# Attention scores and outputs of two kv heads on halves of the TensorE array

**Profiler page.** The page is one execution under the profiler, slowest core; times in us unless marked ns, Lnnn a source line. Parts: engine busy times, 40 slices in busy tenths (PEclk is TensorE's granted clock), DMA queues, the critical chain, the costliest instruction groups (busy, mean ns, idle before and its releaser), DMA issues.

```text
span 273.3 us, 5092 instructions; the slowest of 8 cores (270.1 to 273.5 us)
## 1 busy us (share of the span) xinstructions
PE 257.9 (94%) x2052; PEld 248.4 (91%) x2052; DVE 155.7 (57%) x392; ACT 80.0 (29%) x137; POOL 11.6 (4%) x25
## 2 busy tenths in 40 slices
PE   0699999889999999999999999999999999999994
PEld 0499999889999999899999999999999999999992
DVE  0647426394213761142123248888888888888883
ACT  1327530531410442111111164341234133214310
POOL 1000000511200000000000210000000000000000
PEclk9999999979999999999999999999999999999999
DMA  6999999899987698778999999999999999993002
GB/s 118 350 308 324 315 345 317 278 302 346 300 246 247 192 277 243 252 232 273 296 320 325 335 320 325 309 316 337 323 327 340 322 293 338 330 329 144 0 0 77
DMA packets 18438, 74.95 MB, mean 274 GB/s; under 512 B 1392, under 2 KB 1648, under 8 KB 18160
## 3 DMA queue, kind: packets, MB, share of 16 engines
q1 hardware_dynamic: 18416, 74.64, 85.4%
HBM read 74.11 MB, written 0.52 MB: 273 GB/s over the span
## 4 chain that ended last, share of the span: by engine, by line
PE 82%; DMA 11%; DVE 3%; POOL 2%; ACT 1%; issue 1%; SPq 0%; DVEq 0%; POOLq 0%
PE psum L776 63%; PE psum L921 10%; DMA ring<-in_w_svv 8%; PE psum L828 6%; DMA ring<-in_w_kq 3%; POOL split_lo L384 2%; PE psum L858 1%; DVE split_lo L531 1%; ACT split_hi L424 1%; DVE scratch L763 0%; PE psum L842 0%; PE psum L870 0%; PE psum L788 0%; DVE scratch L596 0%; DVE scratch L595 0%
## 5 line engine op out<-in xcount | busy, mean ns | idle before, releaser
L776 PEld LDWEIGHTS psum<-scratch,ring 128*128 128x128 f32 x704 | 81.9, 190 | 1.7
L776 PE MATMUL psum<-scratch,ring 128*128 128x130 f32 x704 | 82.2, 274 | 0.0
L776 PE MATMUL psum<-h,ring 128*128 128x130 f32 (+1 forms) x640 | 76.0, 275 | 0.3 <-issue 0.3
L776 PEld LDWEIGHTS psum<-h,ring 128*128 128x128 f32 x640 | 73.8, 191 | 0.5 <-issue 0.4
L531 DVE TENSOR_TENSOR split_lo<-ring,split_hi 128x2048 fp32r<-128x2048 f32 (+1 forms) x13 | 29.2, 2256 | 4.5 <-ACT split_hi L424 4.5
L424 ACT ACTIVATE split_hi<-ring 128x2048 fp32r<-128x2048 f32 (+1 forms) x14 | 25.6, 1838 | 5.6 <-DMA ring<-in_w_svv 5.6
L430 ACT ACTIVATE scratch<-psum,const_sb 128x130 f32<-128x130 f32 x24 | 8.7, 368 | 53.9 <-PE psum L776 53.9
L701 DVE TENSOR_TENSOR scratch<-psum,scratch 128x130 f32<-128x130 f32 x16 | 4.7, 294 | 31.7 <-PE psum L776 31.3
L776 PE MATMUL psum<-ring 128*128 128x130 f32 (+1 forms) x80 | 13.7, 338 | 9.5 <-DMA ring<-in_w_kq 9.5
L514 ACT ACTIVATE parts_hi<-scratch 128x128 fp32r<-128x128 f32 x22 | 6.8, 310 | 52.4 <-DVE scratch L755 52.4
L776 PEld LDWEIGHTS psum<-ring 128*128 128x128 f32 x80 | 12.2, 215 | 10.7 <-DMA ring<-in_w_kq 9.5
(11 more groups left out here) (125 smaller groups left out, 258.8 us busy)
## 6 DMA issues: line engine op xcount, KB each, us to landing
ring<-in_w_up SPq DMA_DIRECT2D x22, 1024.0 KB, 11.2
ring<-in_w_down SPq DMA_DIRECT2D x11, 1024.0 KB, 12.6
ring<-in_w_a SPq DMA_DIRECT2D x6, 1024.0 KB, 18.3
ring<-in_w_ga SPq DMA_DIRECT2D x8, 768.0 KB, 19.8
ring<-in_w_gc SPq DMA_DIRECT2D x8, 768.0 KB, 6.0
ring<-in_w_gb SPq DMA_DIRECT2D x8, 768.0 KB, 5.3
ring<-in_w_out SPq DMA_DIRECT2D x4, 1024.0 KB, 8.4
ring<-in_w_u SPq DMA_DIRECT2D x2, 1024.0 KB, 15.4
```

The costliest lines, as they stand in the source:

```text
L776: mm = pe.matmul(bank(z % 4, width), ring[:, n % RING, at + k * P:at + (k + 1) * P], moving[:, k, first:first + width], start=k == 0, stop ...
```

**Old kernel.**

| what | value |
|---|---|
| time, median of 3 (lowest to highest) | 275.75 us (275.01 to 276.0) |
| the profiled execution's own time | 275.83 us |
| its span, slowest of 8 cores (all cores) | 273.3 us (270.1 to 273.5) |
| TensorE busy, matmuls / weight loads | 257.9 us (94%) / 248.4 us (91%), 2052 instructions each |
| VectorE / ScalarE / GpSimd busy | 155.7 / 80.0 / 11.6 us |
| DMA | 74.95 MB, mean 274 GB/s |
| chain that ended last, by engine | PE 82%, DMA 11%, DVE 3%, POOL 2% |

**Reference program.**

```python
# D_MODEL 1024, SEQ 1024, CHUNK 64, WINDOW 128 (2 chunks), 8 heads, 2 kv heads, HEAD_DIM 64, all float32
def sliding_window_attention(q, k, v, q_gain, k_gain, sink):
    ...
    q = rmsnorm(q.reshape(B, S, N_HEADS, HEAD_DIM), q_gain).astype(jnp.float32)
    k = rmsnorm(k.reshape(B, S, N_KV_HEADS, HEAD_DIM), k_gain).astype(jnp.float32)
    ...
    kb = banded(k)          # each query chunk sees the keys of the chunk before and its own
    vb = banded(v)
    s = jnp.einsum('bnqkgd,bnskd->bnkgqs', qc, kb) * (HEAD_DIM ** -0.5)
    ...                     # ALiBi, validity, a sink per head, softmax -> p
    o = jnp.einsum('bnkgqs,bnskd->bnqkgd', p.astype(v.dtype), vb)
    return o.reshape(B, S, N_HEADS * HEAD_DIM)

def hybrid_layer(x, ...):
    z = rmsnorm(x, mix_norm_g) @ w_in + b_in
    ...                     # y_a: gated convolution, y_b: the attention above, y_c: spatial gating
    merged = jnp.sum(gates * proj, axis=2)    # three branch projections, each with its gate
    x = x + merged @ w_out
    up = causal_dwconv(rmsnorm(x, ffn_norm_g) @ w_up, conv_f_w)
    g, val = jnp.split(up, 2, axis=-1)
    return x + (jax.nn.silu(g) * val) @ w_down
```

**Change tried.** The keys lose their zeroed halves: head 0 stays on partitions 0 to 63 and head 1 on 64 to 127 of one tile, with the core's own positions placed first. A score matmul takes the 64 partitions of its head, and the keys of a query chunk are one pattern (for chunk 0 two 64-key blocks that lie 192 apart), so that one matmul replaces two there. The heads alternate, and each writes a bank of its own. An output matmul takes 64 columns of the values, writes the 64 partitions of its head, and reads only that head's probabilities. The order of the constant tables on the host follows the new order of the score tiles.

```diff
-        k_own = sb("k_own", [P, 2, FRAME])
+        k_own = sb("k_own", [P, FRAME])
...
+        halo_scored = sem("halo_scored")
...
-            pool.memset(k_own[HD:P, 0, :], 0.0).then_inc(made, 1)
-            pool.wait_ge(made, 5)
-            pool.memset(k_own[0:HD, 1, :], 0.0).then_inc(made, 1)
-            pool.wait_ge(made, 6)
...
-            for g in range(2):
-                half = slice(g * HD, (g + 1) * HD)
-                dve.scalar_tensor_tensor(out=k_own[half, g, :], in0=k_raw[half, :], scalar=const_sb[half, C_KG:C_KG + 1],
-                                         in1=rs_k[half, :], op0=ALU.mult, op1=ALU.mult).then_inc(k_ready, 1)
+            for to, of in ((slice(0, OWN), slice(OWN, FRAME)), (slice(OWN, FRAME), slice(0, OWN))):
+                dve.scalar_tensor_tensor(out=k_own[:, to], in0=k_raw[:, of], scalar=col(C_KG), in1=rs_k[:, of],
+                                         op0=ALU.mult, op1=ALU.mult).then_inc(k_ready, 1)
...
+                every_key = k_own[:, :].rearrange("p (a t) -> p a t", t=CHUNK)
+                keys = (every_key[:, 0:4:3, :], every_key[:, 0:2, :])
+
+                def scores(g, c, pair):
+                    half = slice(g * HD, (g + 1) * HD)
+                    at = (2 * c + pair) * P
+                    pe.matmul(psum[:, 4 + g, at:at + P], q_main[half, c, 2 * pair:2 * pair + 2, :].rearrange("p j t -> p (j t)"),
+                              keys[c][half], start=True, stop=True)
+
+                def halo_scores(g):
+                    half = slice(g * HD, (g + 1) * HD)
+                    return pe.matmul(psum[:, 6, g * P:(g + 1) * P], q_halo[half, :], k_own[half, OWN:FRAME], start=True,
+                                     stop=True)
+
+                halo_scores(0).then_inc(halo_scored, 1)
                 for c in range(2):
-
-                    window = ((OWN, CHUNK), (CHUNK, CHUNK)) if c == 0 else ((OWN, P),)
-                    for g in range(2):
-                        for pair in range(2):
-                            at = (2 * g + pair) * P
-                            for first, width in window:
-                                pe.matmul(psum[:, 4 + c, at:at + width],
-                                          q_main[:, c, 2 * pair:2 * pair + 2, :].rearrange("p j t -> p (j t)"),
-                                          k_own[:, g, first:first + width], start=True, stop=True)
-                                at += width
-                for g in range(2):
-                    mm = pe.matmul(psum[:, 6, g * P:(g + 1) * P], q_halo[:, :], k_own[:, g, 0:P], start=True, stop=True)
-                mm.then_inc(scored, 1)
+                    for pair in range(2):
+                        scores(1, c, pair)
+                        scores(0, c, pair)
+
+                pe.wait_ge(halo_scored, 1)
+                halo_scores(1).then_inc(scored, 1)
...
-                pe.matmul(bank(7, 512), v_mid[:, :], probs_t[:, 0:512], start=True, stop=True)
-                pe.matmul(bank(4, 512), sv[:, 1, BR:SVV], probs_t[:, 512:1024], start=True, stop=True)
+                for c, v in enumerate((v_mid, sv[:, 1, BR:SVV])):
+                    for g in range(2):
+                        half = slice(g * HD, (g + 1) * HD)
+                        first = (4 * g + 2 * c) * P
+                        pe.matmul(psum[half, 7 - 3 * c, g * 256:(g + 1) * 256], v[:, half], probs_t[:, first:first + 256],
+                                  start=True, stop=True)
                 for g in range(2):
                     first = 1024 + g * P
-                    mm = pe.matmul(psum[:, 5, g * 4 * HALO:(g + 1) * 4 * HALO], sv[:, 0, BR:SVV],
-                                   probs_t[:, first:first + 4 * HALO], start=True, stop=True)
+                    mm = pe.matmul(psum[g * HD:(g + 1) * HD, 5, g * 4 * HALO:(g + 1) * 4 * HALO],
+                                   sv[:, 0, BR + g * HD:BR + (g + 1) * HD], probs_t[:, first:first + 4 * HALO],
+                                   start=True, stop=True)
```

More of the change, by code:

```diff
@@ L571, in _ @@
             stepped(dve.reciprocal(rs_k, rms_k))
-            dve.wait_ge(made, 6)
+            dve.wait_ge(made, 4)
             dve.wait_ge(qk_biased, 1)
-            for g in range(2):
-                half = slice(g * HD, (g + 1) * HD)
-                dve.scalar_tensor_tensor(out=k_own[half, g, :], in0=k_raw[half, :], scalar=const_sb[half, C_KG:C_KG + 1],
-                                         in1=rs_k[half, :], op0=ALU.mult, op1=ALU.mult).then_inc(k_ready, 1)
+            for to, of in ((slice(0, OWN), slice(OWN, FRAME)), (slice(OWN, FRAME), slice(0, OWN))):
+                dve.scalar_tensor_tensor(out=k_own[:, to], in0=k_raw[:, of], scalar=col(C_KG), in1=rs_k[:, of],
+                                         op0=ALU.mult, op1=ALU.mult).then_inc(k_ready, 1)
             def norm_q(j):
@@ L988 @@
     for t in range(8):
-        head = 4 * (t // 2 % 2) + 2 * (t % 2) + row // CHUNK
+        head = 4 * (t // 4) + 2 * (t % 2) + row // CHUNK
         sink[:, t] = a["attn_sink"][0][head]
@@ L1001 @@
     for t in range(8):
-        query[:, t] = OWN + t // 4 * CHUNK + row % CHUNK
-        key[t] = np.concatenate([OWN + half, CHUNK + half]) if t < 4 else OWN + row
+        query[:, t] = OWN + t // 2 % 2 * CHUNK + row % CHUNK
+        key[t] = np.concatenate([OWN + half, CHUNK + half]) if t // 2 % 2 == 0 else OWN + row
     query[rows_halo, 8:] = (OWN - HALO + rows_halo % HALO)[:, None]
```

**After the run.** The edit saved 1.3% of the run time.

| | before | after |
|---|---|---|
| time, median of 6 (lowest to highest) | 275.97 us (275.01 to 277.1) | 272.86 us (272.34 to 312.91) |
| ratio, with its 95% interval | | 0.9872 [0.9832, 0.9912] |
| span of the profiled execution, slowest core | 273.5 us (core 7) | 270.6 us (core 2) |
| TensorE, matmul instructions and busy time | 2052, 257.9 us | 2048, 255.3 us |

A forecast was written before the change was run, and what follows sets the result against it. TensorE was taken as the bound: scores save 0.9 to 2.0 us, outputs 0 to about 1.0, less 0.4 for shape changes, so 0.5 to 2.6. Taking 1.6 gave 274.2 us, range 272.9 to 275.5.

The forecast's parts named there:

- a microsecond saved there reaches the end: Scores and outputs on TensorE: no transfer wait behind them, so what is saved should reach the end nearly whole.
- the scores go at one instruction per 0.11 us: Scores: 0.11 us per instruction, though 16 of 24 stream only 64 keys; 16 + 4 in a row save 0.9 us.
- full overlap leaves 1.1 us for the scores: Scores: if neighbouring heads overlap fully on the two row halves, 1.1 us remain and 2.0 are saved.
- The step that failed: Scores and outputs: 1.6 us saved in sum, as the score loads may overlap only in part.
- the right two ends: Scores and outputs: saving between 0.9 - 0.4 = 0.5 us and 3.0 - 0.4 = 2.6 us.
- The case of the upper end: Scores and outputs: both overlap, saving 2.0 and about 1.0 us, less 0.4 for shape changes, 2.6 us.
- The term that was too small: Attention on TensorE: four changes of array shape, each a hand-over of 0.1 us, 0.4 us in all.
- their guess: Small output matmuls: if the column halves overlap, they fall from 0.34 us to perhaps 0.2.
- The rival: Scores and outputs: nothing overlaps, four shape changes at about 0.25 us eat the 0.9 us; 275.7 us, no separate chance.

The follow-up runs named there:

- the unused matmuls: The change plus four unused full-array matmuls ahead of the spatial-gating values, against the kernel before: 272.04 us, ratio 0.9876.

**Why the prediction was right in its direction and wrong in its size.**

The prediction was 274.2 us, with a range of 272.9 to 275.5; the measured time is 272.86 us, 3.1 us less than before, where about 1.6 was forecast. Of the 3.1 us, 2.50 are traced to the change and 0.6 are not. With the 2.50 alone the time would have been 275.97 - 2.50 = 273.5 us, inside the range; that it came out just below the range rests on the 0.6 us that stay open.

**The main cause.** TensorE works from the scores to nearly the end with one pause of 0.3 us, and the change takes 2.50 us of its work away: 1.62 us at the scores and 0.88 at the outputs, read as intervals of the chain that ended last, from fixed marks ahead of the scores to the transposes behind the attention, equal on all eight cores within 0.01 us. What makes most of it, about 1.6 us (0.73 at the scores, 0.88 at the outputs), is that matmuls of the two heads run side by side, on the two row halves (scores) and column halves (outputs). With the same matmuls ordered head by head, so that neighbours share a half, 1.25 us of the 2.50 were lost, though some pairs still ran together. The other 0.89 us are the plain count: with all 128 rows but one key pattern per chunk, 20 score instructions for 28 saved that much. Each part alone saved its own share, 1.62 with the scores alone and 0.89 with the outputs alone, and they add up.

**What held.** That a microsecond saved there reaches the end: from the transposes of x1 to the last instruction it is 111.94 us before and 111.95 after, and no new wait for weights appears. That the scores go at one instruction per 0.11 us, also with 64 keys: with 20 full-row instructions they took 2.23 us. That full overlap leaves 1.1 us for the scores (ten steps of 0.112) and 0.86 for the large outputs.

**The step that failed.** The prediction had the right two ends, 0.5 us with no overlap and 2.6 with full overlap, and then took 1.6, "as the score loads may overlap only in part". They overlap fully: the weight loads of the two heads start 0.01 us apart, and so do their matmuls. The case of the upper end is what came, with 2.50 us in the intervals. Discounting the overlap, without a row that spoke for a part only, cost 0.9 us.

**The term that was too small.** Each of the four changes of array shape was put at 0.1 us, 0.4 in all. With three unused full-array matmuls put between the scores, which make six more changes, each change cost 0.20 us: a group with 0.22 us of work took 0.42. The Trainium skill ("TensorEngine Tiling (Array Packing)", Key Properties) says that changing the tiling mode drains the engine; the trace fits that with those 0.20 us, and shows the cost only, not how it arises. At the scores this makes 3.13 - 1.12 - 0.40 = 1.61 us, and 1.62 was measured. At the outputs 2.06 - 0.86 - 0.07 = 1.13 us would have been saved without a cost of shape, and 0.88 were, so the two changes there took 0.25 us together, near the 0.2 assumed. The small instructions outdid their guess: the four fell from 0.34 to 0.07 us, where 0.2 was taken. The four changes came to about 0.65 us in all, and those 0.13 us made up for half of what that is above the forecast.

**The rival.** That nothing overlaps and four changes of shape at 0.25 us eat the rest (275.7 us) was wrong in its first half; its price was nearer than the 0.1 us for the row halves (0.20) and too high for the column halves (about 0.12). At 0.65 us in all, the changes would have eaten most of the 0.89 that the removed instructions bring.

**What stays open.** The medians differ by 3.1 us and the intervals account for 2.5, just inside the interval of the ratio (1 - 2.50/275.97 = 0.991). The other 0.6 us lie neither in the attention nor behind it. In the two profiled executions (275.83 and 272.34 us) they can be placed: of the 3.49 us between these, about 2.50 are the intervals, 0.44 the start (the slowest core reaches the products ahead of the scores at 78.33 us for 78.77; over the cores this is 75.4 to 78.8 us in both kernels, so it is chance as far as the record goes), and 0.59 the time outside the slowest core's span, 1.74 us for 2.33. This last part goes with the new scores: on one chip it was 2.4 us at the median before, 2.5 with the new outputs alone, and 1.8 with the new scores alone and with the heads one after the other. Eight more TensorE matmul instructions in an idle stretch, on another chip, gave 2.14 us for 2.6 before, which doesn't settle what sets it. The cores themselves show the gain of the intervals and no more: the median of all core spans fell by 1.4 us with the scores alone (1.62 by the intervals), by 0.8 with the outputs alone (0.89), and by 2.25 with both and the unused matmuls (2.50).

**What to carry to other kernels.**

Where two heads or groups each fill half of the array's rows or columns, give each its half and alternate them in program order: on a TensorE that sets the end, the pair then costs one step, while the same matmuls one head after the other kept only half of the gain. Keep such matmuls together, since each change between the full array and its row halves cost 0.20 us here, nearly two float32 steps, and the two around the column halves 0.25 together. Count steps before anything else: merging two 64-key matmuls into one strided pattern saved 0.11 us per instruction, as a 64-key instruction took as long as one of 128.

**What was not expected of the hardware.**

A half of the array doesn't wait for the other even when the program orders one head wholly before the other. With the outputs in that order, each head has two instructions on `v_mid`, two large ones on `sv` (both L885) and two small ones (L888); the first head's six come first in the program. On TensorE (start us, us, instruction):

```profile
109.98 0.65 PE L885 MATMUL psum<-scratch,v_mid 128*64 128x256 f32 x2
110.46 0.38 PE L885 MATMUL psum<-scratch,sv 128*64 128x256 f32 x1
110.47 0.43 PE L885 MATMUL psum<-scratch,v_mid 128*64 128x256 f32 x1
110.68 0.38 PE L885 MATMUL psum<-scratch,sv 128*64 128x256 f32 x1
110.73 0.38 PE L885 MATMUL psum<-scratch,v_mid 128*64 128x256 f32 x1
110.89 0.23 PE L888 MATMUL psum<-scratch,sv 128*64 128x8 f32 x2
110.95 0.59 PE L885 MATMUL psum<-scratch,sv 128*64 128x256 f32 x2
```

The third `v_mid` instruction, at 110.47 us, can only be the second head's. It starts ahead of the first head's second large `sv` instruction (110.68) and of its small ones (110.89). The scores show the same by their pace: 16 instructions of 0.112 us, eight of one head and then eight of the other, took 1.45 us, the time of 13. The Trainium skill ("TensorE: Matmul & The Clock Gate", Part 3, The mechanism) says that matmuls start and end strictly in program order; this trace speaks against it where the halves differ, and the measurement decides.

The four output instructions that stream only eight probabilities took 0.34 us on the full array, one per 0.11 us like those that stream 128, and 0.07 us on 64 columns each. So the weight load seems to have set the time there: the loads took 191 ns on the full array and 137 ns on half the columns, and those of the two heads start 0.01 us apart.
